# A hybrid decoder layer on eight cores: first weight slab and gain rows ahead of the input rows, three memsets on GpSimd

## What was changed

V0 is issued without waiting for the first chunk of x. The row of g is SyncE's first load, and x 1 to 3 come ahead of the rest of the constants. TensorE spreads all four rows and transposes the second chunk before `V(0, 0)`, and transposes the third behind `V(0, 1)`; the memsets of S, vt_s and Sb go from VectorE to GpSimd, behind its nine inverse roots, as does `runs(0)`. Slabs V1, K, Q and ZA0 are issued behind the roots of chunks 4, 6, 7 and 8 instead of 3, 5, 6 and 7.

```diff
@@ TensorE
             if hf == 0:
+                row(2)
+                row(3)
+                h_tr(0, 1)
                 for j in range(nch):
                     pe.wait_ge(*v_hT.ge(0, j))
-                    if j + 1 < nch:
+                    if 2 <= j < nch - 1:
                         h_tr(0, j + 1)
-                    if j == 0:
-                        row(2)
-                        row(3)
                     if j < 8:
                         V(0, j)
+                    if j == 1:
+                        h_tr(0, 2)
...
-                    pe.wait_ge(*v_init.ge("Sb"))
+                    pe.wait_ge(*o_init.ge("Sb"))
...
@@ VectorE
-        dve.wait_ge(*e_id.ge())
-        dve.tensor_copy(out=con[:, 0:128], in_=conf[:, 0:128]).then_inc(*v_init.up("ident"))
...
         row(0)
         row(1)
+        dve.wait_ge(*e_id.ge())
+        dve.tensor_copy(out=con[:, 0:128], in_=conf[:, 0:128]).then_inc(*v_init.up("ident"))
...
-                    if j == 1:
+                    if j == 0:
                         row(2)
                         row(3)
-                    if j == 3:
+                    if j == 4:
                         dve.wait_ge(*e_con.ge())
...
-                    if j == 4:
+                    if j == 5:
                         dve.wait_ge(*e_wup.ge())
...
-                    if j == 6:
-                        dve.memset(S[:], 0.0).then_inc(*v_init.up("S"))
-                        dve.memset(vt_s[64:128, :], 0.0).then_inc(*v_init.up("vts"))
-                        dve.memset(Sb[0][:], 0.0).then_inc(*v_init.up("Sb"))
...
@@ GpSimd
-        pool.wait_ge(*e_xr[0].ge(0, 0))
         load_slab(0)
         pool.memset(neghalf[:], -0.5).then_inc(*o_nh.up())
-        runs(0)
         for j in range(9):
             h_rstd(0, j)
-            if j in (3, 5, 6, 7):
-                load_slab((3, 5, 6, 7).index(j) + 1)
+            if j in (4, 6, 7, 8):
+                load_slab((4, 6, 7, 8).index(j) + 1)
+        runs(0)
+        pool.memset(S[:], 0.0).then_inc(*o_init.up("S"))
+        pool.memset(vt_s[:], 0.0).then_inc(*o_init.up("vts"))
+        pool.memset(Sb[0][:], 0.0).then_inc(*o_init.up("Sb"))
         pool.memset(qpad[:], 0.0).then_inc(*o_qz.up())
...
@@ SyncE
+        sp.dma_start(out=rowf[:], in_=row_d).then_inc(*e_row.up())
         load_xr(0, 0)
         sp.dma_start(out=conf[:, 0:128], in_=con_d[:, 0:128]).then_inc(*e_id.up())
-        sp.dma_start(out=rowf[:], in_=row_d).then_inc(*e_row.up())
-        load_xr(0, 1)
+        for j in range(1, 4):
+            load_xr(0, j)
         sp.dma_start(out=conf[:, 128:832], in_=con_d[:, 128:832]).then_inc(*e_con.up())
-        load_xr(0, 2)
+        load_xr(0, 4)
         sp.dma_start(out=wupf[0:17, :], in_=wup_d).then_inc(*e_wup.up())
-        for j in range(3, 6):
-            load_xr(0, j)
+        load_xr(0, 5)
```

More of the change, by code:

```diff
@@ L269, in build_program @@
     v_cos, o_hs, o_hb = sig("v_cos"), sig("o_hs"), sig("o_hb")
-    o_nh = sig("o_nh")
+    o_nh, o_init = sig("o_nh"), sig("o_init")
     o_qz, o_x2, o_hv, o_hr, o_ov, o_or, o_yv, o_yr = [sig("o_" + n) for n in ("qz", "x2", "hv", "hr", "ov", "or", "yv", "yr")]
@@ L633, in pe_program @@
                 pe.wait_ge(*v_V.ge(0, 1, 8))
-                pe.wait_ge(*v_init.ge("vts"))
                 for g in range(2):
@@ L1033, in dve_program @@
                 dve.wait_ge(*g_V.ge(0, "s"))
+                dve.wait_ge(*o_init.ge("vts"))
                 dve.tensor_copy(out=vt_s[0:64, 0:512], in_=ps.of("V8")[0:64, :])
@@ L1173, in dve_program @@
                     dve.wait_ge(*a_Sb.ge(*((hf, j - 1) if j else (hf - 1, 7))))
+                else:
+                    dve.wait_ge(*o_init.ge("S"))
                 for hd in range(4):
```

## The computation

```python
h = rmsnorm(x, g_pre)                       # D = 1024
proj = h @ w_in                             # q | k | v | z_a | r | glu | z_b | g_a | g_b
log_a = log_sigmoid(r @ w_a_up + b_a_up) / 16
o, s_new = gla_chunked(q, k, v, log_a, s0)  # state s per head, zero at the start of a prompt
y_a = (rmsnorm(o, g_gla) * silu(z_a)) @ w_a_out
y_b = (silu(layernorm(causal_dwconv(glu_a * sigmoid(glu_g)))) * silu(z_b)) @ w_b_out
x = x + (sigmoid(g_a) * y_a + sigmoid(g_b) * y_b) @ w_o
x = x + sigmoid(x @ w_pg) * (p @ w_pe)
y = rmsnorm(x, g_final)
```

## Where the time went without the edit

| what | value |
|---|---|
| time, median of 3 runs (lowest to highest) | 870.66 us (870.63 to 870.99) |
| span of the profiled execution, slowest core (core 7) | 870.1 us |
| spans of the eight cores | 867.9 to 870.1 us |
| TensorE busy | 835.6 us, 96% |
| VectorE, ScalarE, GpSimd busy | 59%, 46%, 25% |
| TensorE's share of the chain that ended last | 89% |
| DMA engines busy: 0 to 5 us, 5 to 10, 10 to 15, 15 to 20, 20 to 25 | 0.46, 1.01, 1.06, 0.97, 1.01 |
| TensorE busy: 0 to 50 us | 36.4 of 50 us |
| TensorE busy: 50 to 60 us, 60 to 80 us | 9.84, 20.00 us |
| slab loads, 48 | 13.9 us each from issue to landing (median) |

### One profiled run, no edit

The page is one execution under the profiler, slowest core; times in us unless marked ns, Lnnn a source line. Parts: engine busy times, 40 slices in busy tenths (PEclk is TensorE's granted clock), DMA queues, the critical chain, the costliest instruction groups (busy, mean ns, idle before and its releaser), DMA issues.

```text
span 870.1 us, 17040 instructions; the slowest of 8 cores (867.9 to 870.1 us)
## 1 busy us (share of the span) xinstructions
PE 835.6 (96%) x5832; PEld 479.5 (55%) x5832; DVE 509.8 (59%) x839; ACT 403.2 (46%) x820; POOL 219.9 (25%) x366
## 2 busy tenths in 40 slices
PE   4899999999999999999999999999999899999995
PEld 1345666777765666665544455456665444444542
DVE  3759503667637643665588683276783775326568
ACT  2456433566658505342357644346675740220243
POOL 2400104556320201210166001155542000010045
PEclk9989999999999999999999999999999999999998
DMA  8966462676567699967544969776779469984004
GB/s 211 190 96 97 72 95 28 114 112 110 101 98 123 97 206 176 223 151 161 101 121 142 172 160 187 187 144 100 125 122 171 92 165 188 197 151 101 1 33 161
DMA packets 52151, 114.91 MB, mean 132 GB/s; under 512 B 26002, under 2 KB 30226, under 8 KB 45923
## 3 DMA queue, kind: packets, MB, share of 16 engines
q0 software_dynamic: 17872, 63.49, 47.6%
q1 hardware_dynamic: 34196, 50.35, 20.1%
HBM read 145.96 MB, written 19.65 MB: 190 GB/s over the span
## 4 chain that ended last, share of the span: by engine, by line
PE 89%; DVE 4%; issue 2%; DMA 2%; ACT 2%; POOL 0%; DVEq 0%; ACTq 0%; POOLq 0%
PE ps L322 49%; PE ps L345 19%; PE ps L333 6%; PE ps L425 4%; PE pst L372 2%; DMA slab<-wslab 2%; PE ps L723 2%; PE ps L576 1%; PE ps L450 1%; PE ps L595 1%; PE ps L596 1%; DMA xa<-x_p 1%; DVE S0f L1051 0%; PE ps L354 0%; PE ps L626 0%
## 5 line engine op out<-in xcount | busy, mean ns | idle before, releaser
L322 PE MATMUL ps<-hA,slab 128*128 128x384 bf16 (+1 forms) x1344 | 211.5, 317 | 2.1 <-ACT zr L924 1.4
L322 PE MATMUL ps<-hB,slab 128*128 128x512 bf16 x896 | 198.6, 379 | 2.5 <-DVE S0f L1051 2.5
L322 PEld LDWEIGHTS ps<-hA,slab 128*128 128x128 bf16 x1344 | 129.9, 98 | 76.7 <-issue 3.8
L322 PEld LDWEIGHTS ps<-hB,slab 128*128 128x128 bf16 x896 | 87.2, 98 | 103.1 <-issue 3.8
L1319 POOL DMA_DIRECT2D slab<-wslab x48 | 28.8, 601 | 314.5 <-PE ps L322 171.0
L1393 POOL DMA_DIRECT2D rep<-ur x128 | 67.2, 562 | 90.9 <-DVE ur L1151 47.5
L1149 DVE TENSOR_TENSOR ur<-sg,ps 128x384 bf16<-128x384 bf16 (+2 forms) x40 | 23.2, 581 | 83.6 <-PE ps L322 83.6
L345 PE MATMUL ps<-slab,x1T 128*128 128x512 bf16 x256 | 58.5, 379 | 0.0
L322 PE MATMUL ps<-za,slab 128*128 128x384 bf16 (+2 forms) x320 | 58.3, 342 | 0.0
L345 PE MATMUL ps<-slab,mT 128*128 128x512 bf16 x256 | 57.5, 379 | 0.2 <-DVE mT L1272 0.2
L333 PE MATMUL ps<-cv,slab 128*128 128x384 bf16 (+2 forms) x320 | 57.2, 337 | 0.0
(11 more groups left out here) (187 smaller groups left out, 1330.8 us busy)
## 6 DMA issues: line engine op xcount, KB each, us to landing
slab<-wslab POOLq DMA_DIRECT2D x48, 1024.0 KB, 13.9
xt<-x_p SPq DMA_DIRECT2D x16, 512.0 KB, 10.8
S0f<-sgla SPq DMA_DIRECT2D x16, 512.0 KB, 7.5
gss<-S0f SPq DMA_DIRECT2D x16, 512.0 KB, 4.9
y_p<-xt SPq DMA_DIRECT2D x15, 512.0 KB, 2.6
xa<-x_p SPq DMA_DIRECT2D x8, 512.0 KB, 14.7
S0b<-sgla POOLq DMA_DIRECT2D x16, 256.0 KB, 9.0
xb<-x_p SPq DMA_DIRECT2D x8, 512.0 KB, 14.4
```

The source lines that it names most:

```text
L322: ins = pe.matmul(p[:, 0:n], lhsT=sl[:, k * 512 + off:k * 512 + off + 128], rhs=src[:, k, c0:c0 + n], start=(k == 0), stop=(k == 7))
```

## A guess before measuring

TensorE was taken as full from 50 us on, with two waits before that to shorten: 3.5 us from the earlier V0 plus 4.5 us from the moved memsets, 8.0 us in all, giving 862.7 us, range 860.0 to 867.0.

## Timing with the edit

New time over old: 0.9956, so close to no change.

The changed kernel takes 867.60 us (median of 5 runs), the kernel before 870.89 us (median of 5). The ratio is 0.9956, with a 95% interval of 0.9943 to 0.9968: faster by 0.44%. The prediction was 862.7 us with a range of 860.0 to 867.0, so the direction holds, and the time lies 0.6 us above the range. Less than half of the 8 us came: 3.3 us by the medians, 3.8 us by the ratio. One run of the changed kernel, 898.6 us with a granted clock of 0.95 on two cores, is left out of the ratio.

A forecast was written before the change was run, and what follows sets the result against it.

The forecast's parts named there:

- The change can only act in the first 50 us, and what is saved there should reach the end.: Whole kernel: TensorE is full from 50 us on; savings before reach the end, as later slab loads wait for freed buffers.
- The earlier issue brings V0 at 17 us, 4 us gained, less 0.5 for chunks 3 to 5 that come late: 3.5 us.: TensorE's first wait, for slab V0: issued at about 1 us instead of 6.07, it lands sooner; 3.5 us net gain.
- With the memsets on GpSimd, 3.3 us of wait and 1.7 of clock go, less 0.5: 4.5 us.: TensorE's second wait, behind VectorE's memsets at 40.90 to 44.18 us: wait and slow group mostly go, less new stalls; 4.5 us.
- The sum: Whole kernel: 3.5 us from the earlier V0 plus 4.5 from the moved memsets, 8.0 us saved, so 862.7 us.
- V1, issued a chunk later at some 23 us, costs no wait.: Second slab's load: with 15 us to land it comes at 38 us, TensorE wants it at about 41; no wait.
- The way to the other side: First 50 us: late x chunks 3 to 5 starve TensorE, V1 lands late; 872.5 us; chance of slower 0.03.

## Review

### Why the prediction was half right

**The cause of what was measured.** V0 and V1 are the first two weight slabs, and a group is the eight matmuls of one chunk of x with one of them. The change gains because three memsets of 0.91 us each no longer stand on VectorE between TensorE and the copy that TensorE waits for. With the three memsets alone moved, the kernel took 0.9963 of the time before (0.9939 to 0.9987); with the whole change 0.9956 (0.9943 to 0.9968); with the whole change except the memsets 1.0002 (0.9983 to 1.0021). These intervals leave room for an effect of the new order of some 1.7 us either way, but the starts speak against one: TensorE's first group began at 21.0 us before and 21.1 after on the average of eight cores, and the first group of V1 at 44.6 us both with the memsets alone and with the whole change (49.1 before).

**"The change can only act in the first 50 us, and what is saved there should reach the end."** Right in kind. From the first group on slab V1 to the end, the slowest core of before needed 819.1 us and cores without a drop of the clock 819.0 to 819.7 after the change too. But the core that set the time after the change needed 820.6 us: around 680 to 700 us, in and behind a stretch in which TensorE stands still for 2.5 us, its granted clock fell to 0.93 and 0.90, as it does on some cores and not on others: over both profiles the four cores with such a drop needed 820.6 to 821.2 us for this part. The slowest core had escaped that before the change. The prediction took the rest of the kernel as one constant; on the slowest core of each profile it differed by 1.5 us.

**"The earlier issue brings V0 at 17 us, 4 us gained, less 0.5 for chunks 3 to 5 that come late: 3.5 us."** This is the step that failed: the term measured -0.2 us on the slowest cores, and -0.1 on the average of eight. V0 did land early, at 15.7 us. But TensorE's first group began at 21.47 us, where it had begun at 21.23. The prediction had said itself that the DMA engines were full and that the start would only change who gets the bandwidth, and then it named the wrong losers: not chunks 3 to 5 but chunk 1, the very next one, there at 16.2 us (15.2 to 16.3 on the eight cores) instead of 8.4 to 10.0. It also read the order on the engines too loosely. VectorE computes h of chunk 1 ahead of the copy of chunk 0, and TensorE transposes chunk 1 ahead of its first group, so the first group needs chunk 1 although it computes nothing from it: 16.2 plus 5.3 us of square, root, scaling, copy and transposition is 21.5. With the slab held behind the first chunk again, chunk 1 was there at 8.9 us, and the first group waited for the slab and began at 21.58 on the same core (0.6 us later than in the changed kernel on the average of eight): the ratio was 0.9961 against 0.9956.

The Trainium skill, page "DMA: Bandwidth & Descriptors", section "Queues, rings and completion order", says that each DMA engine takes turns between the queue rows that have work for it, a packet at a time. By that rule a slab on GpSimd's queue takes turns with the chunks on SyncE's from its first packet on, and the trace agrees that the two share the bandwidth: the slab issued 4.5 us earlier landed 5.4 us earlier, and chunk 1 came some 7 us later.

**The order on the engines was not the whole of it.** With the first group freed of chunk 1, it ran at 15.2 to 16.4 us on seven cores, and the kernel gained nothing (ratio 0.9959): TensorE stood still before and behind it, and the first group, on seven cores the second and on two most of the third ran at the lower clock, 3.57 us instead of 1.89 for a whole group. With nine useless matmuls in the pauses as well, the second group took 1.89 us on all cores, the third started at 26.4 to 27.7 us instead of 28.4 to 30.5 on seven cores, the first group of V1 on average 2.2 us earlier, and the ratio was 0.9929 (0.9906 to 0.9951; without them 0.9946 to 0.9972). So an early group bought its start with the clock of those behind it. That is not all of it: even with the pauses filled, the first group of V1 came only 1.3 us earlier on average than in the changed kernel, as the second group still waited for the late chunk 1 and started at 22.4 us or later. How the rest of the 5 us that the first group had started earlier was lost is not split further by these runs. The Trainium skill, page "TensorE: Matmul & The Clock Gate", section "What's actually happening", puts it as "the default state is throttled, and activity releases the throttle"; the trace agrees: the group behind the filled pauses ran at the higher level. Two levels a factor of two apart show in the rows (a group of 512 columns each in 3.57 or in 1.89 us; the weight loads of a slow group stand 0.43 us apart, and 512 / 0.43 us is 1.2 GHz).

**"With the memsets on GpSimd, 3.3 us of wait and 1.7 of clock go, less 0.5: 4.5 us."** Right, and a little small. From the first group of V0 to the first of V1 the slowest core needed 29.8 us before (21.2 to 51.0) and 24.4 after (21.5 to 45.9): 5.4 us. On the average of eight cores, three of which had kept their clock before, it was 4.5 us. On the slowest cores the wait of 3.55 us went, the group behind it fell from 3.60 to 1.90 us, and `r(0)`, the matmuls between it and V1, which the prediction had left out, from 1.93 to 1.11. Of these 6.1 us 0.7 came back, in the main as a new wait of 1.16 us for VectorE's copy ahead of the fourth chunk's transposition.

**The sum** was 3.5 + 4.5 = 8.0 us. It measured -0.2 + 5.4 - 1.5 = 3.7 us on the slowest cores' traces, whose spans differ by 870.1 - 866.5 = 3.6.

**"V1, issued a chunk later at some 23 us, costs no wait."** Right in the outcome: its first group follows `r(0)` at 45.87 us without a wait. The issue came at 27.92 us and not at 23 (one chunk earlier it had come at 22.72 before the change). **The way to the other side**, chunks 3 to 5 of x so late that TensorE starves between groups, V1 late too, and all 8 us and 2 more given back, was right that late chunks can starve TensorE. But it was chunk 1, ahead of the first group, V1 was in time, and only the gain of the slab went.

### What to carry to other kernels

When the DMA engines are full, moving one load forward moves another back; name the load that loses, and follow everything that stands behind it in program order on each engine, also what doesn't use it. Small helpers such as memsets belong on an engine that nobody waits for at that moment: 2.7 us of them cost 4.5 us here on the average of eight cores (5.4 on the slowest), as the wait also took the clock down on five of them. And where TensorE starts early only to stand still again, look at the time of the groups behind it before counting the gain.

### What the runs showed of the hardware that was not expected

- A chunk of x of 512 KB landed 4.4 us after its issue as the first load, 6.5 us after it as the second chunk with the slab 3.6 us behind, and some 14 us after it when the slab went out just before it; the slab itself took 14 to 15 us either way (issued at 1.57 us or at 6.07 us).
- Matmuls whose results nobody reads kept the clock up: nine of 512 columns, put where TensorE waited, went with a next group of eight of 1.89 us on all eight cores, against 3.46 to 3.57 on seven of eight without them.
- The same pause of TensorE costs the clock on one core and not on another. Before the change, behind the pause at 41 to 45 us, the next group took 3.60 us on four cores (pauses of 3.5 to 3.9 us), 2.58 on a fifth (3.53) and 1.90 on the other three (3.55, 2.92 and 2.96). Its length does not decide it alone: 3.55 us cost core 7 the clock and core 3 not, and with the memsets back on VectorE in the changed kernel a pause of 2.85 us took the group to 2.8 to 3.6 us on all eight cores. The three that kept their clock had a drop near 690 us instead (0.83 from 690 to 700 us) and ended at 868.3 to 868.6 us, the four that lost it whole at 869.6 to 870.1. What decides it is not shown by these runs.
